# Issuing the four loads of the transposed input from ScalarE's queue

## The diff under test

The four loads of `xT` leave SyncE's program and are issued by ScalarE, as the first thing in its program. SyncE issues its other loads in the same order as before, now one behind the other.

```diff
             sp.dma_start(cols_t[:], cols[:, :]).then_inc(cols_loaded, 16)
             load(U_KC)
-            for i in range(KT // 2):
-                sp.dma_start(xT[:, 2 * i:2 * i + 2, :].rearrange("p k n -> p (k n)"),
-                             x_cols[i]).then_inc(xt_loaded[i], 16)
-                if i == 0:
-                    load(U_KC + 1)
-            for u in range(U_VV, U_KS):
+            for u in range(U_KC + 1, U_KS):
                 load(u)
             for u in range(U_KS, XT_SLOT):
                 load(u)
...
+            for i in range(KT // 2):
+                act.dma_start(xT[:, 2 * i:2 * i + 2, :].rearrange("p k n -> p (k n)"),
+                              x_cols[i]).then_inc(xt_loaded[i], 16)
             hi(U_KC)
             whole_high(0)
             whole_high(1)
```

## The program it belongs to

```python
def reference(x, norm_gains, ffn_w_gate, ffn_w_up, ffn_w_down, ev_w_in, ev_w_out, ...):
    h = x
    for layer in range(DEPTH):
        gains = norm_gains[layer]
        i = layer // 2
        y = rms_norm(h, gains[0])
        if layer % 2 == 0:
            y = attn_ssm_mixer(y, ev_w_in[i], ev_w_out[i], ...)   # starts with h @ w_in
        else:
            y = chunked_gmlp(y, od_w_in[i], ...)
        h = h + rms_norm(y, gains[1])
        y = swiglu_ffn(rms_norm(h, gains[2]), ffn_w_gate[layer], ffn_w_up[layer], ffn_w_down[layer])
        h = h + rms_norm(y, gains[3])
    return h
```

## Baseline

| | |
|---|---|
| time, median of 3 runs | 446.34 us (443.96 to 448.85) |
| the profiled execution: time; span of its slowest core | 448.45 us; 446.7 us |
| TensorE matmul busy | 394.9 us (88%) |
| VectorE / ScalarE busy | 255.4 us (57%) / 205.4 us (46%) |
| DMA moved | 121.75 MB, mean 273 GB/s |
| chain of waits that ended last | PE 54%, issue 24%, DVE 15%, DMA 3%, ACT 2% |
| loads of `xT` | 4 of 512.0 KB, median 11.1 us from issue to landing |

### One profiled run, no edit

The page is one execution under the profiler, slowest core; times in us unless marked ns, Lnnn a source line. Parts: engine busy times, 40 slices in busy tenths (PEclk is TensorE's granted clock), DMA queues, the critical chain, the costliest instruction groups (busy, mean ns, idle before and its releaser), DMA issues.

```text
span 446.7 us, 5557 instructions; the slowest of 8 cores (439.6 to 446.7 us)
## 1 busy us (share of the span) xinstructions
PE 394.9 (88%) x2042; PEld 264.0 (59%) x2042; DVE 255.4 (57%) x412; ACT 205.4 (46%) x339; POOL 63.6 (14%) x61
## 2 busy tenths in 40 slices
PE   2899996999999899999999999999999876767664
PEld 2699765888887677888888887874335211111110
DVE  1865988769977959999997897763102100000001
ACT  2853366335469559877776978741103100000000
POOL 0005049324205730200000001100000000000000
PEclk9999998999999999999999999999999999998999
DMA  6949399312379979999999999999999999999991
GB/s 191 345 126 309 123 271 300 126 48 94 108 210 302 328 244 271 340 331 315 274 328 344 326 316 332 331 327 294 331 325 329 339 324 325 340 306 329 328 326 49
DMA packets 35053, 121.75 MB, mean 273 GB/s; under 512 B 4305, under 2 KB 5457, under 8 KB 34897
## 3 DMA queue, kind: packets, MB, share of 16 engines
q1 hardware_dynamic: 35026, 121.40, 84.8%
HBM read 121.12 MB, written 0.26 MB: 272 GB/s over the span
## 4 chain that ended last, share of the span: by engine, by line
PE 54%; issue 24%; DVE 15%; DMA 3%; ACT 2%; SPq 0%; POOLq 0%; POOL 0%; DVEq 0%; ACTq 0%
PE ps L1487 9%; PE ps L1489 8%; PE ps L1488 8%; PE ps L1480 7%; DVE low L864 2%; DMA xT<-in_x_cols 2%; DVE conv_acc L1011 2%; PE ps L1335 2%; PE ps L1337 1%; PE ps L1336 1%; PE ps L1451 1%; DMA raw<-in_stream 1%; PE ps L1353 1%; PE ps L1354 1%; PE ps L1355 1%
## 5 line engine op out<-in xcount | busy, mean ns | idle before, releaser
L864 DVE TENSOR_TENSOR low<-raw,whi 128x1024 fp32r<-128x1024 f32 x96 | 112.9, 1231 | 17.0 <-ACT whi L446 16.8
L446 ACT ACTIVATE whi<-raw 128x1024 fp32r<-128x1024 f32 x113 | 113.3, 1057 | 18.5 <-DMA raw<-in_stream 8.6
L1480 PE MATMUL ps<-raw,y_own 128*64 128x512 f32 x240 | 59.9, 608 | 16.3 <-DMA raw<-in_stream 15.3
L1487 PE MATMUL ps<-whi,yhi 128*128 128x512 f32 x136 | 55.0, 405 | 1.6 <-DVE ylo L1044 0.7
L1489 PE MATMUL ps<-whi,ylo 128*128 128x512 f32 x136 | 53.3, 392 | 0.0
L1488 PE MATMUL ps<-low,yhi 128*128 128x512 f32 x136 | 53.3, 392 | 0.0
L769 POOL TENSOR_TENSOR low<-raw,whi 128x1024 fp32r<-128x1024 f32 x17 | 41.0, 2425 | 43.9 <-ACT whi L446 43.9
L1480 PEld LDWEIGHTS ps<-raw,y_own 128*64 128x64 f32 x240 | 14.2, 135 | 55.2 <-DMA raw<-in_stream 35.3
L760 POOL TENSOR_TENSOR rst<-stat,half 128x1 f32<-128x1 f32 x9 | 6.8, 782 | 250.7 <-DVE stat L1194 127.5
L1480 PE MATMUL ps<-raw,hid_own 128*64 128x512 f32 x88 | 25.2, 649 | 10.2 <-DMA raw<-in_stream 10.1
L1255 DVE SCALAR_TENSOR_TENSOR prod<-ps,rst,act_out 128x256 f32<-128x256 f32 x5 | 2.4, 483 | 55.1 <-ACT act_out L707 55.1
(11 more groups left out here) (283 smaller groups left out, 664.8 us busy)
## 6 DMA issues: line engine op xcount, KB each, us to landing
raw<-in_stream SPq DMA_DIRECT2D x219, 512.0 KB, 18.6
xT<-in_x_cols SPq DMA_DIRECT2D x4, 512.0 KB, 11.1
rows_gained<-in_gains SPq DMA_DIRECT2D x2, 512.0 KB, 15.5
lnw_bc<-in_ln_w SPq DMA_DIRECT2D x1, 1024.0 KB, 11.1
h<-in_x SPq DMA_DIRECT2D x1, 512.0 KB, 9.5
ws<-in_w_s SPq DMA_DIRECT2D x1, 512.0 KB, 7.3
rows_gained<-in_gains SPq DMA_DIRECT2D x4, 128.0 KB, 16.5
pad<-in_key_pad SPq DMA_DIRECT2D x1, 256.0 KB, 16.5
```

Of the source, the lines that this page charges most:

```text
L446: nc.scalar.activation(whi[:, PLACE[k] % W_SLOTS, :], raw_tiles[raw_slot(k)][:], ACT.Copy).then_inc(hi_done, 1)
L864: V_.tensor_tensor(low_tiles[raw_slot(k)][:], raw_tiles[raw_slot(k)][:], whi[:, s, :].bitcast(f32), ALU.subtract).then_inc(lo_done, 1)
L1480: last = T.matmul(ps[HALF * hf:HALF * hf + HALF, bank, :], operands[hf], raw_tiles[raw_slot(k)][:, 512 * hf:512 * hf + 512], start=first, ...
L1487: T.matmul(o, y[0], w_hi, start=first, stop=False)
```

## On the chip

The edit cost 0.63% of the run time.

The changed kernel took 449.97 us (median of 23 runs), the kernel before 446.88 us (median of 23 runs beside them). The ratio is 1.0063, 95% interval 1.0037 to 1.0089: slower by 0.6%, inside the 1% band but clear of noise, and 0.97 us above the upper end of the predicted range. The medians include slow executions, which the ratio leaves out; without them the changed kernel's median is 448.54 us, inside the predicted range, though the kernel is still slower and not faster.

The account below looks back on a forecast made before the run. The prediction took the first 27 us, where cores fill their buffers, to be bound by the first operands. A first product about 0.8 us earlier gave 446.3 - 0.8 = 445.5 us, range 442.5 to 449.0 us.

Parts of the forecast that it names:

- the 1% band: Whole kernel: time within 1% of the kernel before, given a chance of 0.87; faster by over 1% 0.07, slower 0.06.
- the predicted range: Whole kernel: 442.5 to 449.0 us, around a predicted 445.5 us.
- 0.8 us less was predicted: Whole kernel: 446.3 - 0.8 = 445.5 us, if all of the earlier first product reaches the end through TensorE.
- the input some 2 us earlier: Start-up: the input no longer stands behind the first weight tile and is expected some 2 us earlier.
- the first weight unit some 2 us later: Start-up: the first weight tile no longer stands ahead of the input and is expected some 2 us later.
- the first product about 0.8 us earlier: Start-up, TensorE: the first product needs both input and weight tile, and is expected about 0.8 us earlier.
- all of a shift at the start reaches the end: From start-up to kernel end: the 0.8 us is counted in full, if all of it reaches the end through TensorE.
- the loads which SyncE holds back until the input is used up start when they did: After ScalarE's work up to the squares: bytes before the last weight tile are unchanged, so the next loads start unchanged.
- the slow first pairs of k-tiles to hide the later pieces: First products on TensorE: about 5 us for the first pair hides later input pieces, the last some 3 us later.
- The side that the prediction named as its strongest way to be wrong: Fill: last input piece lands after 20 us, squares and held-back loads 2 to 5 us later; 449 to 451 us.

## Afterwards

### Why the prediction was wrong

**The cause.** The kernel became 0.6% slower, where 0.8 us less was predicted, because splitting one ordered queue in two gave away the order. On the old queue the first weight unit went ahead of the input and landed first (ScalarE got it at 6.35 us on core 0, the input at about 8 us); rounding it on ScalarE and VectorE overlapped with the input's flight. With the input on a second queue, both moved at once: in the first 10 us core 0 got 1.28 MB of input and 1.04 MB of everything on SyncE's queue, instead of 2.11 MB in program order. The first weight unit reached ScalarE at 9.63 us instead of 6.73 us (mean of eight cores). From there 3.1 us of rounding pass before TensorE's first real product (9.18 to 12.31 us on core 6), and that product started at 12.75 us instead of 10.54 us. In a repeat where all cores of 10 of 11 executions kept their clock, TensorE was through the first projections 2.6 us late and the cores ended 2.5 us late (ratio 1.0051, 1.0027 to 1.0075). That the order is the cause and not the second queue is shown by a kernel with one queue and the new order of landing: ratio 1.0076.

The Trainium skill, in "DMA: Bandwidth & Descriptors", section "Queues, rings and completion order", says that each DMA engine takes packets in turn from the queues that have work for it. The trace agrees: in those 10 us the two queues of core 0 moved 344 and 381 packets. The Trainium skill's "DMA: Bandwidth & Descriptors", section "Issuing engines are not separate DMA queues", says that issuing from several engines saves only the sequencer's time for issuing. The trace is near that: the input was issued 0.91 us earlier, and the total in those 10 us rose from 2.11 to 2.32 MB.

**The step that failed.** The prediction expected the input some 2 us earlier, the first weight unit some 2 us later and, from the two, the first product about 0.8 us earlier. The landings came near that: the first input piece landed about 2.6 us earlier (6.2 us instead of 8.8 us, means of eight cores), the weight unit 2.9 us later. What failed is the term made of them: the first product came 2.2 us later. The term was read from the slowest core of one execution, where the input happened to land late and ScalarE sat idle 2.88 us for it. On the other seven cores that idle time was 0.55 to 1.44 us, so there was little input wait to win, while the weight unit's delay, with its 3.1 us of rounding behind it, came through with 2.2 of its 2.9 us. On the core that the prediction had read, core 5, the term was right: its first product came at 11.89 us with the change, 0.80 us earlier than the 12.69 us of the kernel before (in the repeat 0.47 us, so the exact match is luck). On the other seven cores it came 0.8 to 3.6 us later.

**What was right.** That all of a shift at the start reaches the end. Making only the first product late, by one wait and with no load moved, cost 3.3 us per core for 3.6 us of delay. Right, too, was that the loads which SyncE holds back until the input is used up start when they did (25.73 us, 25.77 us before; means of eight cores). For how the shift is carried the prediction named no reason; the profile suggests one. From 40 to 150 us SyncE's loads wait for TensorE to free buffers (core 5 of the kernel before, the largest of those waits: who waited for whom, us in total, times, longest):

```profile
SPq L374 <- PE ps L1326: 62.6, 10, 11.6
```

and the DMA engines run full only after that. The busy time by stage of the same core (us, then PE, PEld, DVE, ACT, POOL busy, granted clock, DMA share, GB/s):

```profile
40.00:150.00 110.00, 104.70 (x650) 84.86 (x649) 91.62 (x195) 62.09 (x116) 43.07 (x34) 0.98 0.61 189
150.00:300.00 150.00, 145.79 (x737) 117.83 (x737) 131.15 (x162) 112.40 (x169) 13.98 (x11) 1.00 0.98 314
300.00:400.00 100.00, 85.14 (x391) 27.91 (x389) 11.71 (x27) 11.34 (x26) 2.08 (x3) 1.00 1.00 324
```

The DMA share is 0.61 up to 150 us, where TensorE is busy for 104.70 of 110 us, and 0.98 to 1.00 afterwards. If a late TensorE frees the buffers late, it delays the loads, and an end in which the DMA engines are full has no slack to make it up. That this is how the delay is carried is argued from these rows, not shown: loads wait for freed buffers after 150 us as well, and no run took the waits away.

**What was half right.** The prediction expected the slow first pairs of k-tiles to hide the later pieces. In the changed kernel they mostly did: ScalarE's first step after the value projection, some 27 us behind the first product, was late by 2.8 us where the first product was late by 2.2 us, so about 0.5 us was lost on the way, in part waiting for the second weight unit. It is not a safe assumption: with the first piece left in place and only the other three moved, the first product was as early as before (10.43 us), but the pieces came behind weights, ScalarE waited 4.22 us for the second one on core 0, and the kernel lost no less than with the whole change (ratio 1.0081, 1.004 to 1.0121).

**The rivals.** The second queue as such is not needed for the loss: imitating the new order of landing on the single old queue gave 1.0076 (1.0048 to 1.0105). Putting three later weight units on ScalarE's queue, in use from 11.44 us on, gave 1.002 (0.9999 to 1.004); a second queue in use from the start with the old order kept was not run. The granted clock is not needed either, as the repeat shows. The side that the prediction named as its strongest way to be wrong, the last input piece landing late and the held-back loads starting 2 to 5 us later (449 to 451 us), is not what happened: with the change those loads started at 25.73 us (25.77 us before; 26.28 us in the repeat; means of eight cores). Nor did a late start of those loads cost so much where it came: with the three later weight units on ScalarE's queue they started at 29.95 us, 4.0 us later than in a repeat of the kernel before, and the cores were 0.5 us longer.

### What to carry to other kernels

A queue is also an order. Before loads are moved to a second queue, ask which of the loads left behind was being served alone, what needs it, and how much work stands behind it: here the two queues shared the engines, and the operand that was first in line, with 3.1 us of rounding behind it against 1.65 us, paid. Read a start-up from the mean of all cores, not from the slowest core of one execution. In this kernel a start that was 2.6 to 3.7 us late, counted where TensorE was through the first projections, came out as cores 2.5 to 3.5 us longer, so nearly all of a delay at the start was paid at the end.

### What was not expected of the hardware

In the profiled execution of the changed kernel, core 6 was granted a mean clock of 0.85 from 150 to 300 us and 0.91 from 300 to 400 us, while core 0 was granted 0.99 and 1.00 in the same stretches. Core 6 still ended at 446.4 us, inside the spread of cores that kept their clock in the kernel before (439.6 to 446.7 us). Its busy time by stage, columns as above:

```profile
150.00:300.00 150.00, 146.22 (x670) 121.09 (x670) 120.10 (x149) 103.33 (x158) 15.74 (x11) 0.85 0.96 316
300.00:400.00 100.00, 99.05 (x442) 43.47 (x443) 23.12 (x39) 19.71 (x36) 2.08 (x3) 0.91 0.97 314
```

TensorE was busy for 99.05 of the 100 us from 300 to 400, where core 5 of the kernel before, granted 1.00, was busy for 85.14 us. So time in which TensorE waits for loads at full clock seems to have taken up part of the loss; no run tests this. What made the clock fall, the runs do not show.
